# Low parts of 29 weight blocks by an accumulating DMA from GpSimd instead of a VectorE subtraction

### Which function is being tuned?

```python
def swiglu(h, w_gu, w_down):
    a, b = jnp.split(h @ w_gu, 2, axis=-1)
    return (jax.nn.silu(a) * b) @ w_down
...
    h = modulate(rms_norm(x, g_ffn1[l]), sh1, sc1)
    x = x + 0.5 * gt1[:, None, :] * swiglu(h, w1_gu[l], w1_down[l])
```

### What was edited?

For blocks 2 to 30 ScalarE makes two copies in place of one: first the negated rounded weights into `w_lo`, then the rounded weights into `w_hi`. GpSimd waits for the first, starts a DMA that reads the same 1 MB of raw weights from HBM again and adds it onto `w_lo`, waits for the high part and for the DMA to land, and then raises `split_lo` in VectorE's place. VectorE no longer makes these low parts. `raw` is still loaded, for ScalarE. Only one such DMA is under way at a time, in the order of the blocks.

```diff
+SUMMED = range(2, 31)
...
+        split_neg, low_in = sem("split_neg"), sem("low_in")
...
-            def hi(p, k):
+            def hi(p, k, summed=False):
...
                 act.wait_ge(raw_in[k], 16 * (p + 1))
                 act.wait_ge(block_done, 2 * p + k + 1)
...
+                if summed:
+                    fn(w_lo[k][:], raw[k][:], scale=-1.0).then_inc(split_neg, 1)
                 fn(w_hi[k][:], raw[k][:]).then_inc(split_hi, 1)
...
                     def step(i, k):
                         if not (second_split and third == 0 and isinstance(i, int) and i + k == 0):
-                            hi(s + i + k, 1 - k)
+                            hi(s + i + k, 1 - k, summed=True)
...
                     if third < 2:
                         with act.Fori(0, 2) as i:
                             for k in range(2):
-                                hi(s + i + k, 1 - k)
+                                hi(s + i + k, 1 - k, summed=True)
...
+            for b in SUMMED:
+                k = b % 2
+                pool.wait_ge(split_neg, b - SUMMED[0] + 1)
+                src = ten["weights"][b * BLOCK:(b + 1) * BLOCK]
+                nc.gpsimd.dma_start(w_lo[k][:].rearrange("p t n -> p (t n)"), src.rearrange("(p n) -> p n", p=P),
+                                    accum_op=ALU.add).then_inc(low_in, 16)
+                pool.wait_ge(split_hi, b + 1)
+                pool.wait_ge(low_in, 16 * (b - SUMMED[0] + 1))
+                pool.wait_ge(split_lo, b)
+                pool.sem_inc(split_lo, 1)
...
                         def step(i, k):
                             b = 2 * (s + i) + k
                             if not (second_split and third == 0 and isinstance(i, int) and i + k == 0):
-                                lo(s + i + k, 1 - k)
+                                if b0 != AT["ffn1"]:
+                                    lo(s + i + k, 1 - k)
...
                         with dve.Fori(0, 2) as i:
                             for k in range(2):
-                                lo(s + i + k, 1 - k)
...
                     else:
+                        dve.wait_ge(split_lo, SUMMED[-1] + 1)
                         final_updates(2 * s, gate, gained=gained)
```

### Where does the old version spend its time?

The page is one execution under the profiler, slowest core; times in us unless marked ns, Lnnn a source line. Parts: engine busy times, 40 slices in busy tenths (PEclk is TensorE's granted clock), DMA queues, the critical chain, the costliest instruction groups (busy, mean ns, idle before and its releaser), DMA issues.

```text
span 2108.4 us, 30325 instructions
## 1 busy us (share of the span) xinstructions
PE 2069.0 (98%) x12246; PEld 1781.0 (84%) x12246; DVE 1388.1 (66%) x2000; ACT 813.7 (39%) x1180; POOL 47.1 (2%) x60
## 2 busy tenths in 40 slices
PE   7999999999999999999999999999999999999998
PEld 6888888888887777889998988788689888989897
DVE  7766675554324674486885867777566469769595
ACT  4222212422332563353342444577443433424243
POOL 2000000000000000000000000000020000000000
PEclk9999999999999999999999999999999999999999
DMA  9555543222222112223222222411133122222222
GB/s 369 218 192 198 199 167 144 88 102 98 99 100 80 61 41 96 85 84 116 91 108 100 100 100 100 161 41 41 43 118 140 40 81 109 101 96 104 100 100 110
DMA packets 36748, 238.41 MB, mean 113 GB/s; under 512 B 4454, under 2 KB 6758, under 8 KB 8872
## 3 DMA queue, kind: packets, MB, share of 16 engines
q1 hardware_dynamic: 35132, 232.10, 29.9%
q10 hardware_dynamic: 1516, 4.94, 0.6%
HBM read 230.73 MB, written 6.29 MB: 112 GB/s over the span
## 4 chain that ended last, share of the span: by engine, by line
PE 91%; DVE 5%; ACT 2%; issue 1%; DMA 0%; POOL 0%; SPq 0%; DVEq 0%; ACTq 0%
PE ps L656 90%; PE ps L1164 1%; DVE ada_acc L2512 1%; DMA ada_slot<-in_ada 0%; DVE w_lo L2321 0%; ACT w_hi L1593 0%; DVE w_lo L2878 0%; ACT normed L1593 0%; DVE act_lo L2387 0%; DVE w_lo L2697 0%; DVE normed L2841 0%; DVE act L2841 0%; ACT square L1593 0%; ACT act L1593 0%; DVE normed L2399 0%
## 5 line engine op out<-in xcount | busy, mean ns | idle before, releaser
L656 PE MATMUL ps<-act_hi,w_hi 128*128 128x512 f32 (+1 forms) x1672 | 614.5, 367 | 0.0
L656 PE MATMUL ps<-act_hi,w_lo 128*128 128x512 f32 (+1 forms) x1672 | 606.3, 363 | 0.0
L656 PE MATMUL ps<-act_lo,w_hi 128*128 128x512 f32 (+1 forms) x1672 | 598.7, 363 | 1.2 <-ACT act_hi L1593 0.8
L1593 ACT ACTIVATE w_hi<-raw 128x2048 fp32r<-128x2048 f32 (+3 forms) x206 | 339.5, 1653 | 302.2 <-PE ps L656 293.1
L656 PEld LDWEIGHTS ps<-act_hi,w_hi 128*128 128x128 f32 x1672 | 316.3, 189 | 51.4 <-issue 1.8
L656 PEld LDWEIGHTS ps<-act_lo,w_hi 128*128 128x128 f32 x1672 | 316.1, 189 | 50.4 <-DVE act_lo L3483 2.0
L656 PEld LDWEIGHTS ps<-act_hi,w_lo 128*128 128x128 f32 x1672 | 316.1, 189 | 49.1
L2321 DVE TENSOR_TENSOR w_lo<-raw,w_hi 128x2048 fp32r<-128x2048 f32 x101 | 233.2, 2309 | 49.0 <-ACT w_hi L1593 47.3
L656 PE MATMUL ps<-hid_hi,w_hi 128*128 128x512 f32 (+1 forms) x680 | 260.7, 383 | 2.8 <-DVE hid_lo L2868 1.7
L656 PE MATMUL ps<-hid_lo,w_hi 128*128 128x512 f32 (+1 forms) x680 | 259.6, 382 | 0.0
L656 PE MATMUL ps<-hid_hi,w_lo 128*128 128x512 f32 (+1 forms) x680 | 259.5, 382 | 0.0
(11 more groups left out here) (426 smaller groups left out, 3185.6 us busy)
## 6 DMA issues: line engine op xcount, KB each, us to landing
raw<-in_weights SPq DMA_DIRECT2D x176, 1024.0 KB, 4.8
ada_raw<-in_ada SPq DMA_DIRECT2D x30, 1024.0 KB, 4.9
ada_slot<-in_ada SPq DMA_DIRECT2D x6, 1024.0 KB, 14.6
bias_rows<-biasrow SPq DMA_DIRECT2D x8, 320.0 KB, 17.2
x<-in_x SPq DMA_DIRECT2D x1, 2048.0 KB, 8.1
table<-bias_rows ACTq DMA_DIRECT2D x1, 2048.0 KB, 9.5
result<-x SPq DMA_DIRECT2D x7, 256.0 KB, 2.2
kept_x<-x ACTq DMA_DIRECT2D x1, 1536.0 KB, 5.1
```

What stands on the lines that cost most here:

```text
L656: return nc.tensor.matmul(out, lhsT, rhs, start=start, stop=stop)
L1593: return nc.scalar.activation(out, in_, func, **kw)
```

### How fast was the old version?

| | before |
|---|---|
| time, median of 2 runs | 2109.95 us (2109.75 to 2110.16) |
| span of the profiled execution | 2108.4 us |
| TensorE busy | 2069.0 us (98%) |
| TensorE weight loads | 1781.0 us (84%) |
| VectorE busy | 1388.1 us (66%) |
| ScalarE busy | 813.7 us (39%) |
| GpSimd busy | 47.1 us (2%) |
| chain that ended last | PE 91%, DVE 5%, ACT 2%, issue 1% |

### Did it help?

Run time went up by 3.2%.

| | before | after |
|---|---|---|
| time, median | 2109.95 us | 2178.75 us (2178.12 to 2179.38, 2 runs) |
| span of the profiled execution | 2108.4 us | 2177.3 us |
| ratio after/before | | 1.0325, 95% interval 1.0295 to 1.0355 |
| TensorE busy | 2069.0 us | 2092.6 us |
| VectorE busy | 1388.1 us | 1323.2 us |

A forecast was written before the change was run, and what follows sets the result against it. TensorE was taken as the bound in the first feed-forward, with low parts arriving too late: 15.5 us from free buffer to ready block, averaged with 10.88, gives a 13.2 us period, 67 us over 29 blocks, 2177 us (range 2112 to 2340).

The forecast's parts named there:

- VectorE's time gives back nothing: First feed-forward: TensorE is the bound, so the 2.29 us of VectorE leaving each block are off the path.
- The adding DMA's own time: First feed-forward, each block: the adding DMA reads two streams, so double a plain 1 MB load's 4.8 us, 9.6 us.
- 3 us for company: Each adding DMA meets raw and ada loads, and a raw load released by its landing overlaps the next one: 3 us.
- near full: Raw and ada loads fill half of the DMA time, an adding DMA of double cost needs as much again.
- A delay taken as a fixed sum: From free buffer to ready block: 2.4 + 9.6 + 0.5 (semaphores) + 3 (company) = 15.5 us.
- The period as the mean of delay and matmuls: With two buffers the block period is the mean of 15.5 and 10.88 us: 13.2 us, 2.3 us more than before.
- 67 us of waiting alone: The block period grows by 2.3 us; over 29 blocks that makes 67 us.
- GpSimd's one-at-a-time chain: If adding is far slower than two streams, this chain sets the period; each further microsecond costs 29 us.

### Why was the prediction right, and where its terms were off?

The prediction was 2177 us, measured were 2178.75. The mechanism is the one it named: the adding DMA with its company is too long to be hidden under a block of matmuls. That the time was met within 2 us is in part luck, since terms that were off made up for each other.

**The main cause, shown.** In the first feed-forward the low part of a block comes too late, because the adding DMA of 1 MB lands 12.5 us after its issue, where 8.4 us were left to hide it (10.88 us of matmuls in a block, less SiLU and the negated copy). TensorE waited for it 26 times, 45.9 us in all. Its length has two parts. The adding itself: the same DMA without the adding landed in 5.1 us, and that kernel took 2112.07 us, as before (ratio 1.0005); with the loads beside it cut to an eighth of their bytes the adding one took 7.9 us and the kernel 2117.86 (one run). The rest, 4.6 us, is the raw and ada loads beside it: SyncE waits for the landing before it reloads the raw buffer, and the ada load stands behind in its queue, so each landing releases both, and they go out between 2.2 us before the next adding DMA and 0.3 us after it (landing in 11.0 us where they were well ahead, in 12.9 where all three went out together). With the raw loads released by ScalarE's copy instead, behind the adding DMA, it landed in 9.0 us and the kernel took 2131.64 us, with the same bytes. So of the loss of 69 us some 47 hang on when the loads are released; 21 remain with all bytes in the better order, and about 7 when the adding DMA runs nearly alone.

**VectorE's time gives back nothing.** Right: 65 us less of it, and no gain in any run. TensorE was the bound, busy for all of the 358 us from 50 to 408 us in the kernel before.

**The adding DMA's own time, 9.6 us estimated as twice a plain load, and 3 us for company.** Measured 7.9 and 4.6. The sum of 12.6 met the 12.5 measured, the split did not: the adding DMA alone took less than twice a plain load (7.9 against 9.6 us), company more. The two are not independent either: without the adding each landing released the loads at least 3.5 us before the next DMA, which then met less of them. Engines "near full" was right for most of a block and wrong on the whole: they are full for about 10 us and idle for two at each landing. The Trainium skill's page "DMA: Bandwidth & Descriptors" gives, in the section "Anatomy of one DMA — SWDGE (gpsimd) path", a fit of 2.0 us plus the bytes over 436 GB/s, as an estimate 4.4 us for 1 MB. The plain GpSimd DMA took 4.9 us at the least here, half a microsecond more, and the measurement decides.

**A delay taken as a fixed sum.** The prediction added start, own time, signal and company. That form does not hold when one term moves: with the start put off by 1.8 us, by ScalarE's two copies in the other order, the kernel took 2180.93 us, a ratio of 1.0327 against 1.0325 and not 26 us more, since the landing shrank to 10.9 us. Company is not a surcharge but load that is served meanwhile; where the ada loads were short, the same shift cost about 9 us (2141.75 against 2132.78 us), which is barely clear of noise.

**The period as the mean of delay and matmuls.** Right in form: a buffer's round is the time until it is ready again and the matmuls of its block, and two buffers share it. From a buffer coming free to its block starting took 13.8 us (257.61 to 271.41) and 15.7 us (269.21 to 284.90) in two neighbouring blocks, 14.7 in the mean and not 15.5. With 10.88 us of matmuls that gives a period of 12.8, yet 13.4 was measured, because the matmuls were slower too: those of the two blocks took 12.8 us (271.41 to 284.25) and 11.2 us (284.90 to 296.13), and with their mean of 12.0 the form gives 13.4.

**The clock, left out of the sum.** The 69 us are 46 us of waiting and 22 us that TensorE was busy longer, where the prediction had 67 us of waiting alone. Behind nine of the 26 waits the granted clock fell to 0.50, that is 1.2 GHz, for about three microseconds. Summed over the stretch in steps of one microsecond, the lower clock took 15 of the 22 us (an estimate: busy time, multiplied by what was missing in the clock). The other 7 go with the stops themselves. Behind the wait that ended at 338.83, at full clock, the first matmul took 0.50 us where later ones take 0.39, and before a wait the last one runs out with none overlapping it, where otherwise one starts every 0.23 us; together 0.27 us a stop and 7 us for 26, an estimate. What a full clock would give back was not tried. By the mean above it would be about half of the 15 us, an estimate too: only the block's matmuls get shorter, not the time until its buffer is ready.

**GpSimd's one-at-a-time chain** was given as the danger above the forecast. It did not bind for most blocks: 22 of the 29 DMAs were released by ScalarE's copy. The other seven went out 0.6 to 1.3 us after their copy, once 3.4, where 0.3 us is the least, so the chain held them back by little.

### What carries over to other kernels?

Where TensorE is the bound, as here, moving work from an engine with slack to a DMA pays nothing, and it costs as soon as the DMA's time to landing no longer fits under a block: compare time from buffer free to data ready, in company of the loads that are under way, with the matmuls of one block. Look at which transfers a landing releases. If bulk loads with room to spare are released by the event that also opens the urgent transfer, they go out just before it or together with it and slow it; wait on the earliest event that frees their buffer instead (here the copy, worth 47 us), and the urgent one goes first.

### What was not expected of the hardware?

- A 1 MB DMA that adds onto SBUF took 7.9 us from issue to landing nearly alone, the same one without the adding 4.9 at the least and 5.1 in the median.
- The order of issue counts for several microseconds: 11.0 us for an adding DMA whose two loads went 2.2 and 1.6 us ahead, 12.9 for one that went out within 0.4 us of both, 9.0 where they came 1.7 and 2.8 us behind. The Trainium skill's page "DMA: Bandwidth & Descriptors" says, in the section "Queues, rings and completion order", that each DMA engine takes turns between the queues that have work. The later raw loads were indeed slowed and not shut out (8.6 us against 4.8 before), so the runs agree that far; how the engines divide their time between an adding and a plain transfer no run here shows.
- The length of a wait alone did not tell whether the granted clock would fall. In the changed kernel it fell to 0.50 for about three microseconds behind waits of 1.81, 1.93, 2.14 and 2.24 us among others, and stayed at 1.00 behind waits of 2.33 and 2.73; in the kernel whose ada loads move an eighth of their bytes it stayed at 1.00 behind one of 3.51 us. What decides it no run here shows.
